# Expert passes of 96 token slots instead of 128, and other filler products in the router's wait

**Trace summary.** How to read it: one execution, slowest core, us unless ns; L and a number is a source line. 1 busy time by engine, 2 the same in 40 slices (tenths; PEclk the granted TensorE clock), 3 DMA queues, 4 the chain that set the end, 5 groups by cost and what they waited for, 6 DMA issues and landing times.

```text
span 1623.8 us, 25086 instructions
## 1 busy us (share of the span) xinstructions
PE 1562.5 (96%) x9392; PEld 1359.0 (84%) x9392; DVE 1314.6 (81%) x1409; ACT 971.1 (60%) x877; POOL 125.9 (8%) x149
## 2 busy tenths in 40 slices
PE   7999999999999999999999999999999999999993
PEld 6897999999999897888888888888888888888882
DVE  5972767767577577988988988988988988989997
ACT  1223454443454436777777777777777777777772
POOL 2120000100012001010010010010010010011211
PEclk9999999999999999999999999999999999999997
DMA  7552657855365227999999999999999999999991
GB/s 196 156 140 59 185 176 239 258 201 185 119 184 123 101 96 293 387 367 378 392 372 372 394 370 379 377 385 373 377 384 374 392 374 382 372 374 381 406 384 28
DMA packets 153169, 466.15 MB, mean 287 GB/s; under 512 B 24008, under 2 KB 28088, under 8 KB 138750
## 3 DMA queue, kind: packets, MB, share of 16 engines
q1 hardware_dynamic: 142302, 436.23, 73.3%
q0 software_dynamic: 7424, 22.29, 5.1%
q10 hardware_dynamic: 3376, 6.73, 1.1%
HBM read 445.58 MB, written 17.72 MB: 285 GB/s over the span
## 4 chain that ended last, share of the span: by engine, by line
PE 86%; DVE 8%; ACT 3%; issue 2%; DMA 1%; SPq 0%; ACTq 0%; DVEq 0%
PE bank L1803 83%; PE bank L1806 3%; DVE piece_lo L1115 2%; DVE ssm L1115 1%; ACT piece_hi L843 1%; DMA r_all<-in_b_glu_dram 1%; ACT ssm L882 0%; DVE r_all L1115 0%; DVE w_lo L1115 0%; DVE scr L1115 0%; DMA piece<-in_w_proj_b_dram 0%; DVE wide L1519 0%; DVE ssm L1761 0%; DVE ssm L1759 0%; DVE r_all L1465 0%
## 5 line engine op out<-in xcount | busy, mean ns | idle before, releaser
L1115 DVE TENSOR_TENSOR w_lo<-weights,w_hi 128x2048 fp32r<-128x2048 f32 x337 | 767.7, 2291 | 94.6 <-ACT w_hi L1047 94.3
L1047 ACT ACTIVATE w_hi<-weights 128x2048 fp32r<-128x2048 f32 x337 | 647.5, 1922 | 222.3 <-PE bank L1803 214.7
L1803 PE MATMUL bank<-w_hi,xg_hi 128*128 128x512 f32 x896 | 352.2, 393 | 2.4 <-DVE xg_lo L1115 1.7
L1803 PE MATMUL bank<-w_hi,xg_lo 128*128 128x512 f32 x896 | 349.3, 390 | 0.0
L1803 PE MATMUL bank<-w_lo,xg_hi 128*128 128x512 f32 x896 | 348.8, 389 | 0.0
L1115 DVE TENSOR_TENSOR piece_lo<-piece,piece_hi 128x1024 fp32r<-128x1024 f32 x126 | 150.7, 1222 | 77.9 <-ACT piece_hi L843 76.9
L1803 PEld LDWEIGHTS bank<-w_hi,xg_hi 128*128 128x128 f32 x896 | 168.5, 188 | 38.6 <-DVE w_lo L1115 2.4
L843 ACT ACTIVATE piece_hi<-piece 128x1024 fp32r<-128x1024 f32 x126 | 129.7, 1055 | 117.1 <-PE bank L1803 77.5
L1803 PEld LDWEIGHTS bank<-w_hi,xg_lo 128*128 128x128 f32 x896 | 168.2, 188 | 35.5
L1803 PEld LDWEIGHTS bank<-w_lo,xg_hi 128*128 128x128 f32 x896 | 168.3, 188 | 34.0
L1803 PE MATMUL bank<-w_hi,hidT_hi 128*128 128x512 f32 x448 | 176.7, 394 | 0.8 <-DVE w_lo L1115 0.8
(11 more groups left out here) (316 smaller groups left out, 1952.6 us busy)
## 6 DMA issues: line engine op xcount, KB each, us to landing
weights<-in_w_moe_gate_dram SPq DMA_DIRECT2D x113, 1024.0 KB, 7.3
weights<-in_w_moe_up_dram SPq DMA_DIRECT2D x112, 1024.0 KB, 7.8
weights<-in_w_moe_down_dram SPq DMA_DIRECT2D x112, 1024.0 KB, 7.1
piece<-in_w_in_dram SPq DMA_DIRECT2D x48, 512.0 KB, 4.3
piece<-in_w_ffn_gate_dram SPq DMA_DIRECT2D x22, 512.0 KB, 4.6
piece<-in_w_ffn_up_dram SPq DMA_DIRECT2D x22, 512.0 KB, 4.4
piece<-in_w_ffn_down_dram SPq DMA_DIRECT2D x22, 512.0 KB, 3.8
out_rows<-x_hi POOLq DMA_DIRECT2D x17, 512.0 KB, 5.4
```

The lines of the kernel that those rows point to most:

```text
L1047: act.activation(w_hi[s % PAIRS][:, :], ring_slot[:, :], ACT.Copy).then_inc(w_hi_ready, 1)
L1115: return dve.tensor_tensor(out, a, b, op)
L1803: signals(pe.matmul(out, lhsT, rhs, start=start, stop=stop, skip_group_check=True), signal)
```

**Starting point.**

| what | value |
|---|---|
| median of 3 runs | 1629.74 us (1623.86 to 1630.06) |
| span of the profiled execution | 1623.8 us (the 1623.86 us run) |
| PE busy | 1562.5 us (96%) |
| DVE busy | 1314.6 us (81%) |
| ACT busy | 971.1 us (60%) |
| products of 512 columns, gate and up | 3 groups of 896 |
| products of 512 columns, down | 3 groups of 448 |
| first indirect gather, issue to landing | 4.3 us (issued at 628.6 us) |
| first product of the first pass | at 637.11 us |

**Computes.**

```python
T, D_MODEL, N_EXPERTS, TOP_K, D_FF_EXPERT = 264, 1024, 8, 2, 3584

def swiglu(x, wg, wu, wd):
    return (jax.nn.silu(x @ wg) * (x @ wu)) @ wd

def moe_swiglu(x, w_router, b_router, wg, wu, wd):
    logits = x @ w_router + b_router
    top_val, top_idx = lax.top_k(logits, TOP_K)
    top_w = jax.nn.softmax(top_val, axis=-1)
    gates = jnp.einsum('blk,blke->ble', top_w, jax.nn.one_hot(top_idx, N_EXPERTS))
    out = jnp.zeros(x.shape)
    for e in range(N_EXPERTS):
        out = out + gates[..., e:e + 1] * swiglu(x, wg[e], wu[e], wd[e])
    return out
```

**Change tried.** The constant CAP = 96 takes the place of 128 wherever a count of slots stands: in the tiles that hold a pass's tokens, in the products' stationary factors and output partitions, in the router's comparisons, and in the number of passes, which is now 8 and 8 more for each further 96 tokens of the fullest expert. The weights that are streamed, and how they are split, stay as they are. In the wait for the first gather, 14 products of 128 columns by an identity in float32 give way to 24 products of a zeroed tile by `y_hi` in the split's format: 12 of 512 columns with 128, 96 and 32 stationary columns, and 12 of 264 columns with 128 and 32.

```diff
 MAXPASS = 3 * NE
+CAP = 96
...
-        xg_hi = sb("xg_hi", [P, KD, P], F32R)
-        xg_lo = sb("xg_lo", [P, KD, P], F32R)
-        hidT_hi = [sb(f"hidT_hi{i}", [P, 4, P], F32R) for i in range(2)]
-        hidT_lo = [sb(f"hidT_lo{i}", [P, 4, P], F32R) for i in range(2)]
+        xg_hi = sb("xg_hi", [P, KD, CAP], F32R)
+        xg_lo = sb("xg_lo", [P, KD, CAP], F32R)
+        hidT_hi = [sb(f"hidT_hi{i}", [P, 4, CAP], F32R) for i in range(2)]
+        hidT_lo = [sb(f"hidT_lo{i}", [P, 4, CAP], F32R) for i in range(2)]
...
-                pool.indirect_dma_start(out=xrow[:, :], out_offset=None, in_=token_rows_dram[:, :],
-                                        in_offset=bass.IndirectOffsetOnAxis(ap=which_i, axis=0)).then_inc(row_gathered, 16)
+                pool.indirect_dma_start(out=xrow[0:CAP, :], out_offset=None, in_=token_rows_dram[:, :],
+                                        in_offset=bass.IndirectOffsetOnAxis(ap=which_i[0:CAP, :], axis=0)).then_inc(row_gathered, 16)
...
-                step(dve.tensor_scalar(DEN[:, 0:1], MX[:, 0:1], float(P), float(NE), ALU.is_gt, ALU.mult))
-                step(dve.tensor_scalar(DEN[:, 1:2], MX[:, 0:1], float(2 * P), float(NE), ALU.is_gt, ALU.mult))
+                step(dve.tensor_scalar(DEN[:, 0:1], MX[:, 0:1], float(CAP), float(NE), ALU.is_gt, ALU.mult))
+                step(dve.tensor_scalar(DEN[:, 1:2], MX[:, 0:1], float(2 * CAP), float(NE), ALU.is_gt, ALU.mult))
...
-            fill(bank[pass_bank[("ye", 1)]], 14)
+            warm = bank[pass_bank[("ye", 1)]]
+            for width, n, times in ((P, 512, 4), (CAP, 512, 4), (P // 4, 512, 4), (P, 264, 6), (P // 4, 264, 6)):
+                for _ in range(times):
+                    mm(warm[0:width, 0:n], spread[:, 0:width], y_hi[:, 0:n], True, True)
             pe.wait_ge(row_gathered, 16)
             for n in range(2):
                 for kk in range(4):
                     at = 512 * n + P * kk
-                    turn_over(bank[pass_bank[("gather", n)]][:, P * kk:P * kk + P], xrow[:, at:at + P], P,
+                    turn_over(bank[pass_bank[("gather", n)]][:, CAP * kk:CAP * kk + CAP], xrow[0:CAP, at:at + P], CAP,
                               filled if kk == 3 else None)
...
-                mm(out, x[0], wt[0], start, False)
-                mm(out, x[0], wt[1], False, False)
-                mm(out, x[1], wt[0], False, stop, through(signal) if ends_slot else signal)
+                mm(out[0:CAP, :], x[0], wt[0], start, False)
+                mm(out[0:CAP, :], x[0], wt[1], False, False)
+                mm(out[0:CAP, :], x[1], wt[0], False, stop, through(signal) if ends_slot else signal)
...
-                        turn_over(ps[:, P * n:P * n + P], rows[:, n % 2, :], P, filled if n == 3 else None)
+                        turn_over(ps[:, CAP * n:CAP * n + CAP], rows[:, n % 2, :], CAP, filled if n == 3 else None)
```

More of the change, by code:

```diff
@@ L319, in trunk_kernel @@
         y_lo = sb("y_lo", [P, D], F32R)
-        pick = sb("pick", [P, 3, P], F32R)
+        pick = sb("pick", [P, 3, CAP], F32R)
         spread = sb("spread", [P, 3 * P], F32R)
-        ROUTER = 2 * D + 2 * 3 * P
+        ROUTER = 2 * D + 3 * P + 3 * CAP
         sb("rest_of_ssm", [P, SSM - ROUTER])
@@ L446, in trunk_kernel @@
         acc = block3(8960, 3, D)
-        silu_e = [ssm[:, 12032 + 512 * i:12544 + 512 * i] for i in range(2)]
-        hid_e = [ssm[:, 13056 + 512 * i:13568 + 512 * i] for i in range(2)]
-        pickg = block3(14080, 3, P)
+        silu_e = [ssm[0:CAP, 12032 + 512 * i:12544 + 512 * i] for i in range(2)]
+        hid_e = [ssm[0:CAP, 13056 + 512 * i:13568 + 512 * i] for i in range(2)]
+        pickg = block3(14080, 3, CAP)
         lnb = block3(14464, 2, D)
@@ L473, in trunk_kernel @@
         silu_turn = ssm[:, 19162:19163]
-        out_rows_dram = nc.dram_tensor("out_rows", [MAXPASS + 2, P, D], F32, kind="Internal").ap()
-        out_stage = lnb[:, 0, :]
+        out_rows_dram = nc.dram_tensor("out_rows", [MAXPASS + 2, CAP, D], F32, kind="Internal").ap()
+        out_stage = lnb[0:CAP, 0, :]
         spare_rows = x_hi[:, 0:4, 0:D // 4].bitcast(F32)
@@ L748, in _ @@
                         wait_emptied(pool, ("fu", f))
-                        pool.dma_start(out_rows_dram[NE + f], spare_rows).then_inc(spare_kept, 16)
+                        pool.dma_start(out_rows_dram[NE + f], spare_rows[0:CAP]).then_inc(spare_kept, 16)
             pool.wait_ge(x_next, 3 * KD)
@@ L1031, in gathered_hi @@
             def gathered_hi(n, ps):
-                act.activation(xg_hi[:, 4 * n:4 * n + 4, :], ps[:, :].rearrange("p (k s) -> p k s", k=4), ACT.Copy)\
+                act.activation(xg_hi[:, 4 * n:4 * n + 4, :], ps[:, 0:4 * CAP].rearrange("p (k s) -> p k s", k=4), ACT.Copy)\
                     .then_inc(xg_hi_ready, 1)
@@ L1037, in output_hi @@
                 for n in range(2):
-                    act.activation(y_hi[:, 512 * n:512 * n + 512], carried_tile_in(act, ("ye", n), i)[:, :], ACT.Copy)\
+                    act.activation(y_hi[0:CAP, 512 * n:512 * n + 512], carried_tile_in(act, ("ye", n), i)[0:CAP, :], ACT.Copy)\
                         .then_inc(y_hi_ready, 1)
@@ L1041, in output_hi @@
                         act.wait_ge(filled, i * len(per_pass.keys) + (len(tiles.keys) + per_pass.filled_ahead + 1))
-                        act.activation(spread[:, 0:T], bank[SPREAD_BANK][:, 0:T], ACT.Copy).then_inc(spread_ready, 1)
+                        act.activation(spread[0:CAP, 0:T], bank[SPREAD_BANK][0:CAP, 0:T], ACT.Copy).then_inc(spread_ready, 1)
             def weights_hi_in_pass(s, i):
@@ L1054, in hidden_hi @@
                                                       - (PER_PASS if f < 2 else 0)))
-                    act.activation(hidT_hi[f % 2][:, :, :], pass_tile_in(act, ("hT", f), i)[:, :]
+                    act.activation(hidT_hi[f % 2][:, :, :], pass_tile_in(act, ("hT", f), i)[:, 0:4 * CAP]
                                    .rearrange("p (f s) -> p f s", f=4), ACT.Copy).then_inc(hidT_hi_ready, 1)
@@ L1077, in one_pass @@
                             wait_pass_emptied(act, ("u", (f - 2) % NFC), i, back=int(f < 2))
-                            act.activation(silu_e[f % 2], pass_tile_in(act, ("g", f), i)[:, :], ACT.Silu)\
+                            act.activation(silu_e[f % 2], pass_tile_in(act, ("g", f), i)[0:CAP, :], ACT.Silu)\
                                 .then_inc(emptied["a"], 1)
@@ L1084, in _ @@
             act.wait_ge(router_zero, 7)
-            act.dma_start(out_rows_dram[MAXPASS + 1], y_lo[:, :].bitcast(F32)).then_inc(out_rows_kept, 16)
+            act.dma_start(out_rows_dram[MAXPASS + 1], y_lo[0:CAP, :].bitcast(F32)).then_inc(out_rows_kept, 16)
             weights_hi_in_pass(0, 0)
@@ L1552, in slots @@
                 for h, (_, m) in enumerate(TILES):
-                    ins = dve.tensor_scalar(out[0:m, h, :], iota[0:m, :], pos_of[0:m, h, bass.ds(i, 1)],
+                    ins = dve.tensor_scalar(out[0:m, h, :], iota[0:m, 0:CAP], pos_of[0:m, h, bass.ds(i, 1)],
                                             weight[0:m, h, bass.ds(i, 1)], ALU.is_equal, ALU.mult)
@@ L1600, in routing @@
                 for c, at in enumerate(rounds):
-                    ins = dve.tensor_scalar(pos_of[:, :, at], POS, float(-P * c), None, ALU.add)
+                    ins = dve.tensor_scalar(pos_of[:, :, at], POS, float(-CAP * c), None, ALU.add)
                 step(ins)
@@ L1604, in routing @@
                 dve.wait_ge(first_which, 1)
-                dve.tensor_copy(which_i, bank[0][:, 0:1]).then_inc(which_ready, 1)
-                step(dve.tensor_scalar(DEN[:, 0:1], MX[:, 0:1], float(P), float(NE), ALU.is_gt, ALU.mult))
-                step(dve.tensor_scalar(DEN[:, 1:2], MX[:, 0:1], float(2 * P), float(NE), ALU.is_gt, ALU.mult))
+                dve.tensor_copy(which_i[0:CAP, :], bank[0][0:CAP, 0:1]).then_inc(which_ready, 1)
+                step(dve.tensor_scalar(DEN[:, 0:1], MX[:, 0:1], float(CAP), float(NE), ALU.is_gt, ALU.mult))
+                step(dve.tensor_scalar(DEN[:, 1:2], MX[:, 0:1], float(2 * CAP), float(NE), ALU.is_gt, ALU.mult))
                 step(tt(DEN[:, 0:1], DEN[:, 0:1], DEN[:, 1:2], ALU.add))
@@ L1614, in routing @@
                 dve.wait_ge(rexp_ready, 1)
-                step(dve.tensor_scalar(first_of_last, DEN[:, 0:1], float(P), float(P * NE), ALU.mult, ALU.add))
+                step(dve.tensor_scalar(first_of_last, DEN[:, 0:1], float(CAP), float(CAP * NE), ALU.mult, ALU.add))
                 step(dve.tensor_scalar(DEN, EX, 1.0, None, ALU.add))
@@ L1627, in row_places @@
                 W1, W2, T1, T2, DIF = small3[5], small3[6], small3[0], small3[1], small3[2]
-                dve.tensor_scalar(SC, POS, float(P), float(P * (NE - 1)), ALU.is_ge, ALU.mult)
-                dve.tensor_scalar(EQ, POS, float(2 * P), float(P * (NE - 1)), ALU.is_ge, ALU.mult)
-                step(dve.tensor_scalar(LG, WAY, float(-P), float(P * NE + P), ALU.mult, ALU.add))
```

(32 more changed lines are left out.)

**Predicted.** The prediction took TensorE's stream to bound the passes: products give 0, turn-overs 2 us, an earlier first pass up to 1 us, about 3 us off in sum, so 1626 us, 8 times in 10 between 1612 and 1636 us.

**Outcome.** New time over old: 1.0074, so slower.

| | before | after |
|---|---|---|
| median, us | 1628.87 (1623.86 to 1630.06, 4 runs) | 1639.65 (1637.86 to 1640.39, 4 runs) |
| span of the profiled execution, us | 1623.8 | 1636.1 |
| ratio of the times, 95% interval | | 1.0074 (1.006 to 1.0088) |

What follows compares the result with a forecast made beforehand.

Steps and rivals of the forecast that it cites:

- TensorE sets the pace in the passes: In the passes: TensorE carries 86% of the chain of waits, VectorE has nearly 5 us to spare; only TensorE's stream pays.
- The load of the stationary factor gets shorter: Ahead of each product: load falls from 188 ns to about 162 ns, already fits under the product ahead, so gains nothing.
- 13 ns over the 213 ns of streaming are a fixed cost: In the 4032 products of 512 columns: 227 ns apart, 213 streaming, remaining 13 taken as fixed, so they give 0.
- Turn-overs give about 2 us: In the passes' 288 block turn-overs: moving side falls from 128 to 96 columns, at most 4 us, counted as 2 us.
- The filler takes 4.2 us instead of 6.12: Before the first pass, in the gather's wait: shorter filler, so the first pass may start up to 1 us sooner.
- The strongest slower way: In the passes: an expert with more than 96 tokens makes 16 passes, some 2570 us; slower overall had chance 0.14.
- The second one named: In the products: a narrower stationary factor loads worse, 5 ns a product, 1646 us; slower overall had chance 0.14.

**Why the prediction was wrong: the distance between products is not a fixed cost.**

The forecast was 1626 us, about 3 us less than the 1629.74 us then known, and 1612 to 1636 us as a range. The kernel took 1639.65 us, beside 1628.87 us before.

**The main cause.** The kernel became 0.74% slower because each of its 4032 expert products now starts about 4 ns later after the one ahead of it: 144 of them in a row took 33.25 us, 32.69 us before. With the stationary factor's 128 columns put back (and with them the 512 bytes between its blocks, the products' 128 output rows and the width of the copies that write the tiles), capacity and filler as changed, the stretch took 32.71 us and the kernel as long as before (ratio 1.000, 0.9989 to 1.0011). The 227 ns of before were a favourable case, in which a stationary block of all 128 columns starts at the same place as the moving rows, counted modulo 256 bytes. The change lost both halves of it. Blocks of 96 columns that still lay 512 bytes apart took 33.13 us (ratio of the time 1.0061, 1.0044 to 1.0078), 0.42 us more than the 32.71 us, out of 0.54 us in all: that is the width's part. The changed kernel's blocks lie 384 bytes apart, so that every other one starts 128 bytes off, which is the rest: in its trace the distances to products of such blocks have a mean of 231.5 ns, the others 230.3 ns. With all 128 columns, but the tiles moved by 128 bytes, the kernel took 1647.22 us beside 1626.84 us. In blocks of products that nobody reads, with VectorE and ScalarE idle, the same differences showed, so neither the copies nor the splitting of weights make them. A product of 96 columns always has 96 output rows too; the two were not parted.

Point by point:

- *TensorE sets the pace in the passes, so only its stream counts.* Right: 86% of the chain before and after, busy throughout at the full granted clock, and the passes' added 11.6 us are its own: the distances from one product to the next sum to 910.7 us before and 924.3 us after, 13.6 us more (about 16 us from the steady distances, less 2 us from the 60-odd over 245 ns). The turn-overs and the products behind them took back 1.5 us of that, and the products with the slots' token numbers, also 96 columns now, 0.45 us.
- *The load of the stationary factor gets shorter, to about 162 ns, and stays hidden.* Right in the number: 162 ns instead of 188. The Trainium skill, page "TensorE: Matmul & The Clock Gate", section "LDWEIGHTS (loading the stationary operand)", puts the load's time at the number of columns over 1.2 GHz; by that, as an estimate, 32 columns fewer are 26.7 ns less, and the trace's 26 ns agree, while the whole record of 188 ns is longer than the 106.7 ns that it makes of 128 columns.
- *Of the 227 ns, 13 ns over the 213 ns of streaming are a fixed cost, so the products give 0.* This is the step that failed: they gave 13.6 us more. The 13 ns depend on the stationary block's width and place: 13.4 ns in the favourable case, 16.7 ns for 96 columns at the same place, 18.4 ns for them 128 bytes off, 19 to 20 ns for 128 columns off it (226.7, 230.0, 231.7 and 232.4 to 233.4 ns, in blocks of 200 products with nobody reading them). The prediction asked only whether the 13 ns shrink with the columns; from the favourable case, narrower came out as longer. By the Trainium skill, page "TensorE: Matmul & The Clock Gate", section "Back-to-back issue gap", an isolated product of 512 columns follows the one ahead after 512/2.4 + 2.5 = 215.8 ns at the full clock (an estimate by its formula), and in a sustained stream of loads and products after about 131 ns; no stream of such products here had a mean under 226.7 ns, and the measurement decides.
- *Turn-overs give about 2 us.* About right: eight in a row went from 0.79 us (633.94 to 634.73) to 0.61 us (636.00 to 636.61); summed over the passes' distances the gathered rows' gave 1.5 us and the hidden rows' 0.9 us, but the product behind each group of the hidden rows started later, 0.9 us in all, so that 1.5 us are left.
- *The filler takes 4.2 us instead of 6.12, and the first pass may start up to 1 us sooner.* Wrong. It took 7.25 us, because it was priced at the full clock and ran at a granted clock of 0.50, 1.2 GHz, for its first 5 us and somewhat longer; the old one too had run at half the clock (granted 0.50 from 628 to 633.5 us). It cost nothing in the end: from the products with the slots' token numbers to the first product of the passes it is 9.69 us (628.44 to 638.13), 9.76 us before (627.35 to 637.11). The forecast had the wrong path here. The first product waits for VectorE to make the low part of the gathered rows, and VectorE, in both kernels, went to that without a pause from its arithmetic for the router: it began at 637.24 us, 8.80 us behind those products, and at 636.10 us before, 8.75 us behind them, though the turn-overs were issued later after the change (636.00 us, 7.56 us behind them; 633.94 us and 6.59 us before). By these rows a shorter filler would have gained little here. That is read from the two traces; the filler was not put back alone.
- *The strongest slower way: more than 96 tokens for an expert, and 16 passes.* It did not come: still 896 products in each group of the gate and up products, 8 passes. The second one named, 5 ns more a product, is what happened, with the wrong reason beside it: the narrower factor does not load for longer (162 ns instead of 188), its products follow each other later.

**What to carry to other kernels.**

In a dense stream of products, measure the distance from start to start for the stationary shape and place that the change will have before calling what lies over the streaming time fixed. Cutting the stationary columns from 128 to 96 at the moving rows' place cost 1.5% of the distance here (226.7 to 230.0 ns). Off that place it cost nothing: 128 bytes off, products of 512 columns were 232.4 ns apart with 128 stationary columns and 231.7 ns with 96. In long streams such as these, where fewer rows are wanted, keep blocks of 128 columns, 512 bytes apart, at the moving rows' place modulo 256 bytes, and leave the spare columns unread. A layout that moves such tiles by 128 bytes can cost as much as a real change: 1647.22 us against 1626.84.

**What the runs showed of the hardware that was not expected.**

- With 128 stationary columns, in the format of the split, at the moving rows' place, products of 512 columns settle into a distance of 226 to 227 ns and keep it. In all other cases tried the distances run through a repeated order instead, mostly from 224 to 236 ns in the changed kernel, and their mean is 229 to 235 ns. It happens in a filler as well, without the splitting of weights beside it.
- It is the place against the moving rows that counts and not the address by itself: in the passes the tiles of the favourable case start at a multiple of 256 bytes, in the blocks of 200 products that nobody reads 128 bytes past one, together with their moving rows, and the distance was 227.1 ns on average in the first (those under 245 ns) and 226.7 ns in the second. These places are those that the kernels' own order and sizes of tiles give. The period of 256 bytes is worked out from four offsets: 0 and 256 bytes keep the short distance, 32 and 128 bytes lose it. What in the chip makes it so was not shown.
- At the half clock (granted 0.50) nothing of this is seen: in the changed kernel's filler the products of 512 columns followed each other after 427 ns whether the stationary factor had 128, 96 or 32 columns, which is 512 columns at 1.2 GHz. The filler of the changed kernel, run at the half clock, so hid the very difference between its widths.
